# Sparse attention layer: unscaled probabilities turned by a matmul with a diagonal of factors

## Chip, cores and metric

The kernel runs on one core of one Trainium2 chip. The metric is the time of one execution on the device in microseconds, the median over several runs.

## The reference

One inference step of a decoder with two layers, on a prompt of 512 positions and on 8 samples that each add one position to 1024 past ones. Layer 0 is a Mamba-2 mixer, layer 1 native sparse attention (NSA) with 16 heads in 4 key/value groups and three branches: compressed keys, selected blocks, sliding window. The change lies in layer 1, in the selected and the window branch of the prompt. With 512 positions all blocks are selected and the window holds all, so both are causal attention over their own keys and values:

```
s_s = jnp.einsum('bqgrd,bgqksd->bgrqks', qg, k_sel) + tab[...]
p_s = masked_softmax(s_s, ok_s)          # e / sum(e)
o_s = jnp.einsum('bgrqks,bgqksd->bqgrd', p_s, v_sel)
...
mixed = jnp.einsum('btchd,bthc->bthd', o * jax.nn.silu(z), gate)
y = x + mixed.reshape(bsz, t, NSA_WIDTH).astype(x.dtype) @ w_out
```

So each probability is its exponential times two factors of its query and head: one over the sum, and the gate of the branch. All data are float32.

## The kernel before

The five engines run their own programs, written out by hand and tied by semaphores. After layer 0 comes the prompt's part of layer 1, the function `turn(i)` of each engine, once for each key/value group i of 0 to 3. Groups 1 and 2 (on VectorE 0 to 2) are passes of a loop on the chip, so counts and addresses there come from registers.

A group begins with what is left of its projections, compressed keys and the compressed branch. Then comes a loop over k, 16 steps (`NK`) and two or three more for what trails. A step is one pair of heads (hp), one branch (r) and one block of 128 queries (a), in this order, a running fastest; the two heads e = 0, 1 of it are units u = 2k + e. The keys of a step are n = (a + 1) x 128, as the attention is causal. What happens to a step, with the line of the profile:

- TensorE computes the scores of step k (L1706), queries by keys, into one of three banks of PSUM.
- VectorE adds the bias from `strip` and takes the row's maximum in one instruction (L1970, which reads its accumulator afterwards), into one of four tiles `s_sb`, and negates the maximum (L1975).
- ScalarE takes the exponential in place (L1831) and the row's sum into `den`.
- In its pass k + 1 VectorE takes the reciprocals of both sums (L1956) and scales the exponentials in place by the reciprocal and the gate `gtok` (L1958), one instruction for each head, and posts `n_ready`.
- In pass k + 1 TensorE turns the scaled probabilities, block of 128 keys by block, from `s_sb` into bank 5 (e = 0) or 6 (e = 1) of PSUM. The helper `tr` (L328) issues a transpose, with `s_sb` stationary and the identity moving; its records show as L328, together with all others of the helper.
- In pass k + 2 VectorE (e = 0, L1949) and ScalarE (e = 1, L1823) copy the turned blocks to `p_block`. TensorE may fill a bank again only when it is copied (`pt_dve`, `pt_act`).
- After every fourth step TensorE multiplies by V (L1723), all four blocks of queries at once, and VectorE multiplies by the SiLU gate and adds (L1941, L1942).

In pass k TensorE's order is: scores of k; pieces of the next group's projections (`PIECES`, L1591 and L1601, at 12 of the 16 steps); the product with V, where one is due; the turning of step k - 1. In group 3, which has no next group, `first_sequence` puts preparations of the samples' attention behind the turning at steps 2, 3, 6, 8, 10 and 12 (transposes of page keys, L328, and the hidden layer, L1217). ScalarE's order in pass k is: the copy of step k - 2; the exponentials of step k; copies of projections (L1758, L1763) or, in group 3, of turned pages (L1212) and a SiLU (L1224) that needs a table load. VectorE's order is: product with V's gate; copy of step k - 2; reciprocals and scaling of step k - 1; bias and maximum of step k; sums of projections (L1882) and of weights (L1865 to L1870).

The strips, weights and pages are loaded by SyncE, some copies between tiles by GpSimd; none of their transfers belongs to the scaling or the turning.

Of the kernel before, what the change touches and what calls it, by code (L numbers as in the profile page):

```python
# [13 lines left out]
ALU = mybir.AluOpType  # L14
# [137 lines left out]
class Arena:  # L152
# [5 lines left out]
    def take(self, n):  # L158
        a = self.at
        self.at += n  # L160
        assert self.at <= self.size, (self.at, self.size)
        return self.block[:, a:a + n]
# [18 lines left out]
def _build(nc, io, ctx):  # L181
    stage_sems = []

    def sem(name):
        stage_sems.append(nc.alloc_semaphore(name=name))
        return stage_sems[-1]
# [7 lines left out]
    def sig(name, per=1):  # L194
        return Signal(sem(name), per)
# [1199 lines left out]
    den = take(32)  # L1395
    rden = take(2)

    sum_rows = mixed[:, 6:8].rearrange("p k t -> p (k t)")
# [16 lines left out]
    pt_act, pt_dve, pv_done, of_out = sig("pt_act", UN // 2), sig("pt_dve", UN // 2), sig("pv_done", 4), sig("of_out", 4)  # L1415
    top_done = sig("top_done", UN)
    carrier = sem("carrier2")
    dve_nsa = sig("dve_nsa", 3 + 4 + UN // 2 + 4)
# [24 lines left out]
    with nc.Block() as block:  # L1443
# [113 lines left out]
        def _(pe):  # L1557
# [63 lines left out]
            def turn(i, more=True, first=False):  # L1621
# [71 lines left out]
                for k in range(NK + 2):  # L1693
# [32 lines left out]
                    if 1 <= k <= NK:  # L1726
                        a = step(k - 1)[2]
                        for e in range(2):
# [7 lines left out]
                            for b in range(a + 1):  # L1736
                                mm = tr(psum[:, 5 + e, b * P:(b + 1) * P], s_sb[v % 4][:, b * P:(b + 1) * P], P)
                            mm.then_inc(pt_full.sem, 1)
# [15 lines left out]
        def _(act):  # L1754
# [10 lines left out]
            def turn(i, more=True, first=False):  # L1765
# [49 lines left out]
                act.wait_ge(z2_ready.sem, z2_ready.at(i, 1))  # L1815
                for k in range(NK + 2):
                    if k >= 2:
                        a = step(k - 2)[2]
# [39 lines left out]
        def _(dve):  # L1858
# [27 lines left out]
            def turn(i, more=True):  # L1886
# [49 lines left out]
                for k in range(NK + 3):  # L1936
# [14 lines left out]
                    if 1 <= k <= NK:  # L1951
                        hp, r, a = step(k - 1)
                        v = 2 * (k - 1)
                        n = (a + 1) * P
                        dve.wait_ge(p_ready.sem, p_ready.at(i, v + 2))
                        s.link(nc.vector.reciprocal(rden, den[:, v:v + 2]))  # L1956
                        for e in range(2):
                            s.post(nc.vector.tensor_scalar(s_sb[(v + e) % 4][:, 0:n], s_sb[(v + e) % 4][:, 0:n], rden[:, e:e + 1],  # L1958
                                                           gtok[:, a, bass.ds(i * 4 + 2 * hp + e, 1), 1 + r],
                                                           ALU.mult, ALU.mult), n_ready)  # L1960
                    if k < NK:
# [711 lines left out]
```

## Time and profile before

| | |
|---|---|
| median of 3 runs | 1551.28 us (1545.27 to 1551.9) |
| profiled execution | 1555.97 us, span 1554.4 us |
| TensorE (PE) busy | 1401.5 us, 90% of the span |
| VectorE (DVE) busy | 821.0 us, 53% |
| ScalarE (ACT) busy | 525.3 us, 34% |
| granted clock of TensorE, mean | 0.948 |
| sparse loops of groups 0 to 3 begin at about | 782.6, 911.4, 1042.6, 1164.6 us |

Times in the profile are counted from the start of the span. PEld is TensorE's load of stationary operands, which overlaps its matmuls. The ends of matmuls are modelled, so the time from one group of records to the start of the next is the better measure of a pitch. A clock of 1.00 is 2.4 GHz, 0.50 is 1.2 GHz. In a timeline several instructions of a kind are one row, with their count behind the x.

### The profile page before, as it was taken

To read this page: it belongs to the slowest core of one execution; us is meant where nothing else is said; L and a number is where in the kernel's file an instruction comes from. 1 tells how busy PE (TensorE), PEld (TensorE's weight loads), DVE (VectorE), ACT (ScalarE), POOL (GpSimd) and SP (SyncE) were. 2 spreads that over 40 slices of the span, in tenths; PEclk is the share of its full clock that TensorE was granted. 3 is DMA by queue.
4 is the path that set the end of the run, shared out by engine and by line. 5 is a ranking of instruction groups with operands and counts; after the bars stand their busy time and mean duration, and the time that the engine had idled before them with its cause. 6 is when DMAs were issued, how large, how long until landed. Compare 5 with 4: busy or idle time off the path is not lost. (4 is left out here: it accounts for less than half of the span.)

```text
span 1554.4 us, 22902 instructions
## 1 busy us (share of the span) xinstructions
PE 1401.5 (90%) x7776; PEld 1089.0 (70%) x7776; DVE 821.0 (53%) x2026; ACT 525.3 (34%) x968; POOL 106.5 (7%) x147
## 2 busy tenths in 40 slices
PE   6979989999989788989999899899877789999998
PEld 2868778778877677868866777676564566677676
DVE  2137577668568710143368267447717446556553
ACT  4132442442443211110333323323335434444412
POOL 0011121121121100001000000000000000000000
PEclk7989999999999989989999999899878889999999
DMA  6065555556445419022510620521143066676501
GB/s 185 4 190 164 167 174 155 174 177 199 138 166 165 141 55 250 22 61 58 140 42 25 140 69 1 122 69 41 46 107 99 9 166 170 173 193 176 192 13 55
DMA packets 143208, 182.25 MB, mean 117 GB/s; under 512 B 46964, under 2 KB 104748, under 8 KB 142780
## 3 DMA queue, kind: packets, MB, share of 16 engines
q1 hardware_dynamic: 131768, 141.31, 31.8%
q0 software_dynamic: 11344, 39.79, 9.2%
q8 instruction: 45, 0.74, 0.2%
q14 instruction: 51, 0.42, 0.1%
HBM read 158.93 MB, written 26.52 MB: 119 GB/s over the span
## 5 line engine op out<-in xcount | busy, mean ns | idle before, releaser
L275 PE MATMUL psum<-arena 128*128 128x260 f32 x1536 | 353.0, 387 | 8.4 <-DMA arena<-in_ssd_w_in 8.4
L275 PEld LDWEIGHTS psum<-arena 128*128 128x128 f32 x1536 | 290.6, 191 | 57.3 <-DMA arena<-in_ssd_w_in 8.8
L1591 PE MATMUL psum<-arena 128*128 128x260 f32 x1120 | 264.1, 391 | 3.8 <-PEq L191 2.5
L328 PE MATMUL psum<-arena 128*128 128x128 f32 (+10 forms) x1372 | 189.2, 280 | 76.6 <-DVE arena L1958 32.3
L1591 PEld LDWEIGHTS psum<-arena 128*128 128x128 f32 x1120 | 210.1, 191 | 49.5 <-issue 12.4
L328 PEld LDWEIGHTS psum<-arena 128*128 128x128 f32 (+10 forms) x1372 | 147.8, 143 | 132.7 <-issue 41.9
L1831 ACT ACTIVATE arena<-arena 128x128 f32<-128x128 f32 (+3 forms) x128 | 71.9, 562 | 161.4 <-DVE arena L1975 156.7
L1882 DVE TENSOR_TENSOR arena<-psum,arena 128x260 f32<-128x260 f32 x100 | 42.7, 427 | 149.0 <-PE psum L1591 148.0
L1217 PE MATMUL psum<-arena 128*128 128x252 f32 x512 | 118.5, 385 | 1.8 <-ACT arena L1212 1.8
L1217 PEld LDWEIGHTS psum<-arena 128*128 128x128 f32 x512 | 95.8, 192 | 15.3 <-ACT arena L1212 2.4
L1077 PE MATMUL psum<-arena 128*128 128x260 f32 x400 | 92.1, 394 | 4.8 <-PEq L600 4.8
L1077 PEld LDWEIGHTS psum<-arena 128*128 128x128 f32 x400 | 78.6, 197 | 18.2 <-issue 5.5
L903 DVE SCALAR_TENSOR_TENSOR arena<-arena 128x512 f32<-128x512 f32 x96 | 71.7, 747 | 22.6 <-ACT arena L812 18.3
L1970 DVE CUSTOM_DVE_ANT_0 arena<-psum,arena 128x128 f32<-128x128 f32 (+3 forms) x128 | 62.4, 488 | 20.9 <-issue 14.2
L283 ACT ACTIVATE arena<-psum 128x520 f32<-128x520 f32 x48 | 28.9, 601 | 117.6 <-PE psum L275 117.5
L1706 PE MATMUL psum<-arena 64*128 64x128 f32 (+3 forms) x256 | 59.4, 495 | 0.7 <-DVE arena L1932 0.7
L2070 PE MATMUL psum<-arena 128*128 128x256 f32 (+1 forms) x256 | 58.7, 386 | 0.0
L1958 DVE TENSOR_SCALAR arena<-arena 128x128 f32<-128x128 f32 (+3 forms) x128 | 51.5, 444 | 8.5 <-DVE arena L1956 7.9
L1124 DVE TENSOR_TENSOR arena<-psum,arena 128x520 f32<-128x520 f32 x8 | 5.6, 700 | 94.2 <-PE psum L1077 94.2
L2070 PEld LDWEIGHTS psum<-arena 128*128 128x128 f32 x256 | 47.8, 190 | 7.5 <-issue 0.4
L1723 PE MATMUL psum<-arena 128*64 128x512 f32 (+3 forms) x256 | 46.8, 516 | 4.4 <-issue 2.1
L925 DVE SCALAR_TENSOR_TENSOR arena<-arena 128x520 f32 (+1 forms) x16 | 24.2, 1549 | 47.8 <-ACT arena L870 47.8
(301 smaller groups left out, 1676.5 us busy)
## 6 DMA issues: line engine op xcount, KB each, us to landing
arena<-in_cache_kv SPq DMA_DIRECT2D x128, 256.0 KB, 4.5
arena<-in_ssd_w_in SPq DMA_DIRECT2D x16, 1024.0 KB, 5.4
arena<-in_nsa_w_in SPq DMA_DIRECT2D x16, 1024.0 KB, 5.3
arena<-scr_rows POOLq DMA_DIRECT2D x16, 520.0 KB, 6.7
arena<-in_ssd_w_in SPq DMA_DIRECT2D x16, 512.0 KB, 5.5
arena<-scr_rows POOLq DMA_DIRECT2D x8, 1024.0 KB, 6.6
arena<-in_state_ssm POOLq DMA_DIRECT2D x16, 512.0 KB, 6.4
arena<-scr_bc SPq DMA_DIRECT2D x16, 512.0 KB, 4.7
```

Of the source, the lines that this page charges most:

```text
L275: mm = nc.tensor.matmul(psum[:, b + h, 0:HALF], w[:, k, n % 2 * P:(n % 2 + 1) * P], xn[:, k, h * HALF:(h + 1) * HALF], start=(k == 0), sto ...
L328: return nc.tensor.transpose(out, in_, ident[0:k, 0:k])
L903: nc.vector.scalar_tensor_tensor(act_[:, c, 0:SEQ], raw[:, c, k:k + SEQ], w, act_[:, c, 0:SEQ], ALU.mult, ALU.add)
L1077: mm = nc.tensor.matmul(psum[:, n % 2 * 2 + h, 0:HALF], rooms[n // 2 % 2][:, k, n % 2 * P:(n % 2 + 1) * P], src[:, k, h * HALF:(h + 1) * H ...
L1217: mm = nc.tensor.matmul(out, w1[:, t, j, :], kct_s[:, t, j % 8, :, j // 8:j // 8 + NCS], start=(j == 0), stop=(j == 15))
L1591: mm = nc.tensor.matmul(half_bank(bank), w[:, k, :], x[:, k, :], start=(k == 0 and m in (0, 1, 3, 4)), stop=(k == 3), skip_group_check=m i ...
L1706: nc.tensor.matmul(psum[:, 2 + u % 3, 0:n], qT[lo, hp, a * P:(a + 1) * P], kd[lo, r, 0:n], start=True, stop=True).then_inc(s_full.sem, 1)
L1723: mm = nc.tensor.matmul(psum[e * 64:e * 64 + 64, 7, b * P:SEQ], vtok[:, b, 1 + r, DH:P], p_row(e, b), start=(b == 0), stop=(b == 3))
L1831: nc.scalar.activation(s_sb[u % 4][:, 0:n], s_sb[u % 4][:, 0:n], ACT.Exp, bias=ntop[:, u:u + 1], accum_out=den[:, u:u + 1]).then_inc(p_rea ...
L1958: s.post(nc.vector.tensor_scalar(s_sb[(v + e) % 4][:, 0:n], s_sb[(v + e) % 4][:, 0:n], rden[:, e:e + 1], gtok[:, a, bass.ds(i * 4 + 2 * hp ...
L1970: nc.vector.tensor_tensor_reduce(out=s_sb[u % 4][:, 0:n], in0=psum[:, 2 + u % 3, 0:n], in1=strip[:, 2 * hp + e, n - 1::-1], scale=1.0, sca ...
L2070: mm = nc.tensor.matmul(psum[:, bank, 0:T - FH if half else FH], w_out[n // 4][:, k, n % 4 * P:(n % 4 + 1) * P], mixed[:, k, cols], start= ...
```

## The change

VectorE no longer scales the exponentials. It multiplies the two reciprocals of a step by the two gates, one instruction on 128 x 2, into a new tile `rgate`, and posts `rgate_done`. ScalarE, at the start of its pass k, waits for that and writes for each head a diagonal: a copy of the identity, 128 x 128, scaled by the head's column of `rgate`, into one of four new tiles `scaled_one`; these post `n_ready`. TensorE turns the unscaled exponentials by a matmul in place of the transpose: `s_sb` is stationary as before, the diagonal is the moving operand, so that the factors come in with the turning. The new tiles take 544 more columns of SBUF. Nothing else differs.

```diff
--- before.py
+++ after.py
@@ -1394,6 +1394,9 @@
     ntop = take(32)
     den = take(32)
     rden = take(2)
+    rgate = take(32)
+
+    scaled_one = [take(P) for _ in range(4)]
 
     sum_rows = mixed[:, 6:8].rearrange("p k t -> p (k t)")
     w_sums = [room.rearrange("p (k n) -> p k n", k=4) for room in (sum_rows[:, 0:512], sum_rows[:, 512:1024], take(512))]
@@ -1414,6 +1417,7 @@
     s_full, s_out, p_ready, n_ready, pt_full = (sig(n, UN) for n in ("s_full", "s_out", "p_ready", "n_ready", "pt_full"))
     pt_act, pt_dve, pv_done, of_out = sig("pt_act", UN // 2), sig("pt_dve", UN // 2), sig("pv_done", 4), sig("of_out", 4)
     top_done = sig("top_done", UN)
+    rgate_done = sig("rgate_done", UN // 2)
     carrier = sem("carrier2")
     dve_nsa = sig("dve_nsa", 3 + 4 + UN // 2 + 4)
     NK = UN // 2
@@ -1734,7 +1738,8 @@
                                 w = pt_act if e else pt_dve
                                 pe.wait_ge(w.sem, w.at(i, k - 1))
                             for b in range(a + 1):
-                                mm = tr(psum[:, 5 + e, b * P:(b + 1) * P], s_sb[v % 4][:, b * P:(b + 1) * P], P)
+                                mm = nc.tensor.matmul(psum[:, 5 + e, b * P:(b + 1) * P], s_sb[v % 4][:, b * P:(b + 1) * P],
+                                                      scaled_one[v % 4], start=True, stop=True)
                             mm.then_inc(pt_full.sem, 1)
                     if not more:
                         first_sequence(k)
@@ -1814,6 +1819,12 @@
                     copy(i + 1, 1, 1)
                 act.wait_ge(z2_ready.sem, z2_ready.at(i, 1))
                 for k in range(NK + 2):
+                    if 1 <= k <= NK:
+                        act.wait_ge(rgate_done.sem, rgate_done.at(i, k))
+                        act.sem_inc(carrier, 1)
+                        for v in (2 * k - 2, 2 * k - 1):
+                            nc.scalar.activation(scaled_one[v % 4], ident, ACT.Copy, scale=rgate[:, v:v + 1])\
+                                .then_inc(n_ready.sem, 1)
                     if k >= 2:
                         a = step(k - 2)[2]
                         v = 2 * (k - 2) + 1
@@ -1951,13 +1962,10 @@
                     if 1 <= k <= NK:
                         hp, r, a = step(k - 1)
                         v = 2 * (k - 1)
-                        n = (a + 1) * P
                         dve.wait_ge(p_ready.sem, p_ready.at(i, v + 2))
                         s.link(nc.vector.reciprocal(rden, den[:, v:v + 2]))
-                        for e in range(2):
-                            s.post(nc.vector.tensor_scalar(s_sb[(v + e) % 4][:, 0:n], s_sb[(v + e) % 4][:, 0:n], rden[:, e:e + 1],
-                                                           gtok[:, a, bass.ds(i * 4 + 2 * hp + e, 1), 1 + r],
-                                                           ALU.mult, ALU.mult), n_ready)
+                        s.post(nc.vector.tensor_tensor(rgate[:, v:v + 2], rden, gtok[:, a, bass.ds(i * 4 + 2 * hp, 2), 1 + r],
+                                                       ALU.mult), rgate_done)
                     if k < NK:
                         hp, r, a = step(k)
                         n = (a + 1) * P
```

## Rows read from the trace of the kernel before

**Rows 1.** Busy time by engine in stretches: start:end, length, engines, clock, DMA share, GB/s.

```profile
782.60:851.10 68.50, 67.20 (x344) 47.06 (x342) 52.83 (x172) 24.76 (x75) 2.07 (x4) 1.00 0.08 24
851.10:864.20 13.10, 8.02 (x35) 4.37 (x34) 6.71 (x22) 4.29 (x11) 2.20 (x4) 0.74 1.14 227
911.40:981.70 70.30, 68.83 (x345) 48.28 (x343) 52.90 (x173) 24.77 (x75) 2.06 (x4) 0.98 0.08 24
...
1164.60:1246.20 81.60, 63.15 (x306) 40.64 (x304) 49.37 (x172) 36.65 (x94) 0.00 (x0) 0.84 0.20 55
...
858.00:859.00 1.00, 1.00 (x6) 1.00 (x7) 0.25 (x2) 0.00 (x0) 0.00 (x0) 0.50 1.09 205
```

**Rows 2.** Waits of TensorE, 782.6 to 851.1 us: total, times, longest.

```profile
PE psum L328 <- DVE arena L1958: 1.3, 2, 1.1
```

**Rows 3.** Groups of TensorE's matmuls by shape, 782.6 to 851.1: busy us, mean ns.

```profile
L328 PE MATMUL psum<-arena 128*128 128x128 f32 x66 | 10.4, 284 | 1.3 <-DVE arena L1958 1.3
...
L1706 PE MATMUL psum<-arena 64*128 64x128 f32 x16 | 2.9, 322 | 0.0
```

**Rows 4.** Timeline of TensorE in layer 0: start us, length us, count.

```profile
110.62 1.47 PE L328 MATMUL psum<-arena 128*128 128x128 f32 x12
111.94 1.06 PE L726 MATMUL psum<-arena 128*128 128x128 f32 x8
112.83 3.68 PE L275 MATMUL psum<-arena 128*128 128x260 f32 x16
```

**Rows 5.** Timeline of all engines at step 3 of group 0.

```profile
796.54 0.15 DVE L1956 RECIPROCAL arena<-arena 128x2 f32<-128x2 f32 x1
796.86 0.87 DVE L1958 TENSOR_SCALAR arena<-arena 128x384 f32<-128x384 f32 x2 [0.17 <-DVE arena L1956]
...
797.39 0.93 PE L328 MATMUL psum<-arena 128*128 128x128 f32 x6
```

**Rows 6.** Groups of VectorE and of ScalarE by shape, 780 to 1245: busy us, mean ns.

```profile
L1975 DVE TENSOR_SCALAR arena<-arena 128x1 f32<-128x1 f32 x128 | 19.7, 154 | 4.4
...
L1831 ACT ACTIVATE arena<-arena 128x128 f32<-128x128 f32 x32 | 12.9, 402 | 38.4 <-DVE arena L1975 37.3
...
L1823 ACT ACTIVATE arena<-psum 128x128 f32<-128x128 f32 x16 | 4.3, 272 | 23.6 <-PE psum L328 23.6
```

**Rows 7.** Timeline of all engines in the tail of group 0.

```profile
853.01 0.17 DVE L1956 RECIPROCAL arena<-arena 128x2 f32<-128x2 f32 x1
...
853.35 0.89 DVE L1958 TENSOR_SCALAR arena<-arena 128x384 f32<-128x384 f32 x2 [0.17 <-DVE arena L1956]
...
853.91 0.93 PE L328 MATMUL psum<-arena 128*128 128x128 f32 x6 [1.36 <-DVE arena L1958]
...
855.07 0.72 ACT L1831 ACTIVATE arena<-arena 128x512 f32<-128x512 f32 x1 [1.82 <-DVE arena L1975]
...
856.90 0.17 DVE L1956 RECIPROCAL arena<-arena 128x2 f32<-128x2 f32 x1 [0.42 <-ACT arena L1831]
...
857.83 1.57 PEld L328 LDWEIGHTS psum<-arena 128*128 128x128 f32 x8 [3.23 <-DVE arena L1958]
857.83 1.97 PE L328 MATMUL psum<-arena 128*128 128x128 f32 x8 [2.99 <-DVE arena L1958]
...
859.84 0.60 ACT L1823 ACTIVATE arena<-psum 128x512 f32<-128x512 f32 x1 [2.60 <-PE psum L328]
...
860.54 3.77 PE L1723 MATMUL psum<-arena 128*64 128x512 f32 x16 [0.73 <-issue]
```

**Rows 8.** The page's part 5, costliest groups: busy us, mean ns, idle before.

```profile
L1958 DVE TENSOR_SCALAR arena<-arena 128x128 f32<-128x128 f32 (+3 forms) x128 | 51.5, 444 | 8.5 <-DVE arena L1956 7.9
```

**Rows 9.** Waits of TensorE in group 3, 1164.6 to 1246.2 us.

```profile
PE psum L328 <- DVE arena L1958: 14.9, 11, 2.8
```

**Rows 10.** Timeline of all engines in group 3, around step 12.

```profile
1215.66 1.28 ACT L1224 ACT_TABLE_LOAD   x1
...
1216.48 0.66 PE L328 MATMUL psum<-arena 128*128 128x128 f32 x4 [2.07 <-DVE arena L1958]
```

## The prediction

> **What bounds the kernel now.** I read the stretches first. In the sparse layer of the prompt there are four key/value groups, each with a loop of 16 steps over (head pair, branch, block of 128 queries). In groups 0 to 2 TensorE also runs the next group's projections between the steps: from the first scores to the last of these it is busy 67.20 of 68.50 us in group 0 and 68.83 of 70.30 in group 1, at a granted clock of 1.00 and 0.98, nearly all of it the 2.4 GHz level; VectorE is busy 52.83 and ScalarE 24.76 in the first of them [rows 1]. So TensorE sets the pace there, and what VectorE does is covered. The rest of group 0, the tail of 13.10 us, has TensorE busy 8.02, and group 3, which has no next group, 63.15 of 81.60 [rows 1]: there the chain through VectorE and ScalarE shows. In the waits of TensorE for the first stretch the scaling that the change removes (L1958) appears with 1.3 us in two waits [rows 2]. That is about all that a faster VectorE can return in it.
>
> **What a turned block costs on TensorE.** This decides the case, so I counted records against the code. In that first stretch the code turns the probabilities of steps 0 to 13, for two heads (a + 1) blocks each: 2 + 4 + 6 + 8 three times, and 2 + 4, makes 66 blocks; the trace has 66 records of L328 with this shape [rows 3]. One record per transpose. The scores of the four steps with 128 keys are 8 calls of matmul, and the trace has 16 records of them [rows 3]. A matmul on these f32 operands is two instructions, a transpose is one. The same shape, 128 x 128 onto 128 x 128, occurs both ways in the other layer: 12 transposes take 111.94 - 110.62 = 1.32 us to the next start, 0.110 each; the 4 matmuls of L726 are 8 records and take 112.83 - 111.94 = 0.89 us, 0.111 per record and 0.222 per block [rows 4]. The change turns its blocks with a plain matmul, probabilities stationary and the diagonal moving, so the same shape: each block goes from 0.110 to 0.222 us, 0.111 more. The four groups have 4 x 80 = 320 blocks, so 35.5 us of TensorE at the full clock.
>
> A rule speaks against this change, and more harshly. The rows give a factor of 2 between the two forms. The Trainium skill (TensorE: Matmul & The Clock Gate, Terms) says that trn2's transpose mode is 4 times faster for FP32; by that a block would cost 0.333 us more. The trace agrees in sign but not in size, and the sum below stands on the rows.
>
> **The parts.**
> 1. *Steps 0 to 12 of groups 0 to 2.* 62 blocks behind each of which the next matmul waits: 62 x 0.111 = 6.9 us per group, nothing to hide it.
>
> 2. *New wait on ScalarE.* At each step ScalarE now waits for the factors before it writes two diagonals, copies the odd head's previous turned blocks and does the exponentials; product copies and, in group 3, the transposed page copies stand in the same queue. Take step 3 of group 0: the reciprocal starts at 796.54, the scaling at 796.86 and TensorE's transposes at 797.39, 0.85 after the reciprocal [rows 5]. After the change VectorE issues a multiply of 128 x 2 instead; its nearest row is L1975's 128 x 1, 0.154 us. A diagonal is 128 x 128 on ScalarE: between the copy out of PSUM, 0.272, and the exponential with its sum, 0.402 [rows 6]. I take 0.30, nearer the copy as nothing is accumulated, and 0.20 more for the second behind it. Then the even head can go 0.32 + 0.15 + 0.04 + 0.30 + 0.04 = 0.85 after the reciprocal, just as now, and the odd head some 0.5 later or more, since it also needs ScalarE's copy of the previous blocks, which now stands behind the diagonals. Mostly that is covered by projections. I put 0.7 us per group for the uncovered places (the first step, steps 3, 7 and 11, and the product with V that wants the late copy); bounds 0 and 2.
>
> 3. *The tail of groups 0 to 2.* Removed are scalings of 0.89 us (step 14) out of VectorE's chain from reciprocal, 853.01, to the next exponential, 855.07 [rows 7]; 0.15 comes in, so 0.74 less, of which some 0.65 stays, because ScalarE's two diagonals and copy (0.48 + 0.04 + 0.5 + 0.38 = 1.4 after the reciprocal; 0.38 for 256 columns lies between 0.272 for 128 and 0.60 for 512) end at about the same moment. The step before gives about 0.4. So the last reciprocal, 856.90 [rows 7], comes 1.05 earlier. The last 8 transposes run at the lower level, as the clock is 0.50 there, 1.2 GHz [rows 1]: their weight loads take 1.57 / 8 = 0.196 us each [rows 7]. Eight more instructions cost 1.57 at that level. Sum -1.05 + 1.57 = +0.5 before ScalarE's copy, 0.60, and the product with V [rows 7].
>
> 4. *VectorE's own saving.* 128 scalings, 51.5 us [rows 8], against 64 multiplies of 0.15, 9.6 us: 42 us less busy. It is worth what parts 2 and 3 say, since TensorE waited for it only there and in group 3.
>
> 5. *Group 3.* TensorE waited 14.9 us for L1958 in 11 waits [rows 9], so here the chain does gain, some 0.5 us in steps with nothing between. But six of the turnings (34 blocks) stand ahead of other work on TensorE that delays the next scores: 34 x 0.111 = 3.8 us, more in the part at the lower clock. And ScalarE's queue now delays the turning: at step 12 its table load begins at 1215.66 and the transposes start at 1216.48 [rows 10]; the diagonals would come behind the load's 1.28 us and the SiLU. Such places (also the product with V that waits for the late copy, and the exponentials behind a second table load) are worth some 2 us. 3.8 + 2 + 2 for the tail and the lower clock - 3 of chain makes about +5; bounds 0, if the idle 18 us swallow all, and +12, if none of 80 blocks is hidden and a third of them runs at 0.196.
>
> No transfer is added or moved; a later TensorE only moves the weight loads behind its products by the same amount.
>
> Sum: 3 x (6.9 + 0.7 + 0.5) + 5 = 29.3 us. The profiled execution took 1555.97 us with a span of 1554.4, which lies 4.7 us above the median of the three runs, 1551.28; it should come to about 1585, and the median to 1551.3 + 29.3 = **1580.6 us**, 1.9% slower.
>
> **The rivals.**
> - *A block stays one instruction* (not slower). If this matmul, with a diagonal as moving operand, went through TensorE in 0.110 us as the transposes do, 62 x 0.111 and the tail's 1.57 vanish: 3 x (0.7 - 1.05) = -1 us, and group 3 with -3 of chain and +2 of ScalarE's queue -1: about 1549 us. The place is the turning itself; a cost of 2 / 320 = 0.006 us per block already tips it. For it: a record of either kind has the same pitch [rows 4]. Against it: every matmul counted has two records [rows 3, 4]. 9 in 100, of which 3 with a gain above 0.5%.
> - *The clock no longer falls in the tails.* TensorE is idle two short times instead of one long one and busy longer between. At the 2.4 GHz level the last turning would take 16 x 0.111 = 1.8 us, where it now takes 1.97, so the tail is at -1.1 instead of +0.5, and the product with V, 3.77 now [rows 7], would save another 1.4: 3 us per group, 9 in all, and up to 5 in group 3: 1566 us. Against it: the clock fell although 0.93 us of transposes (853.91) stood between the idle times, and of the 3.0 us of idle time behind them [rows 7] some 2 remain. 8 in 100.
> - *The transposes lose a factor of 4.* Then a block costs 0.333 more: 62 x 0.333 = 20.6 us per group, 8 x 3 x 0.196 - 1.05 = 3.7 in each tail, 0.7 of waits and 12 in group 3: 1551 + 3 x 25 + 12 = about 1638 us. It is the rule of the Trainium skill named above; rows 4 speak against it, since the shape is the same. 4 in 100.
>
> **How the numbers follow.** My forecast has 79 in 100; the three rivals 21. The measurement of this kernel can tell about 0.5%, 7.8 us, from no change. Slower by more: 79 + 8 + 4 = 0.91; within: 0.06; faster by more: 0.03. For the range: below, group 3 at 0, the tails at -2.5 and no waits give 3 x 4.4 = +13, and the second rival lies there too, so 1562; above, waits of 2 and a tail of 1.5 with +12 in group 3 give 3 x 10.4 + 12 = +43, so 1594. The first and the third rival lie outside with 13 in 100.
>
> **What would show it.** On TensorE a new group of 640 records of 128 x 128 onto 128 x 128, 0.11 each to the next start, and 320 fewer of L328. Loop stretches of groups 0 to 2 of 75 to 77 us with TensorE as busy as now. VectorE some 42 us less busy, ScalarE 30 to 40 more. First exponentials after the reciprocal 0.3 to 0.6 us sooner in the tails, the last turning sooner by 1 us and longer by 1.6. ScalarE's copies of the odd head late by 0.5 to 1 us. I am wrong if the new group has 320 records or a pitch of half of this, or if the loop stretches keep their 68.5 us.

## The result and the profile after

The changed kernel takes 1568.49 us, the median of four runs (1565.13 to 1570.89); the kernel before took 1551.59 on the same chip. The ratio is 1.0103, with an interval of 1.0068 to 1.0138: 17 us slower. The profiled execution took 1566.14 us with a span of 1564.6, at a mean granted clock of 0.961 where it was 0.948. The two profiled executions differ by 10.2 us only, as the one of before took 4.4 us more than the median above and this one 2.3 less.

The first lines are the page's totals of busy time and, from its part 5, the groups of the new matmul and the new diagonals (busy us, mean ns, idle before).

```profile
PE 1416.9 (91%) x8096; PEld 1118.9 (72%) x8096; DVE 779.4 (50%) x1962; ACT 561.8 (36%) x1096; POOL 106.6 (7%) x147
...
L1741 PE MATMUL psum<-arena 128*128 128x128 f32 x640 | 90.1, 289 | 26.0 <-ACT arena L1826 25.9
L1826 ACT ACTIVATE arena<-arena 128x128 f32<-128x128 f32 x128 | 44.3, 394 | 119.3 <-DVE arena L1967 119.3
```

320 blocks have become 640 records, as the count of [rows 3] had it. VectorE is 41.6 us less busy, ScalarE 36.5 us more. A diagonal takes 0.394 us, as much as an exponential of the same shape [rows 6], and not the 0.30 that I took from the copy out of PSUM.

Next come four stretches of the changed kernel, in the columns of [rows 1]: the loop of group 0, its tail, the tail of group 1, and the loop of group 3 (from its first scores to its last ones).

```profile
776.20:851.15 74.95, 73.48 (x410) 54.87 (x408) 46.50 (x163) 33.12 (x105) 2.06 (x4) 1.00 0.08 22
851.15:861.43 10.28, 7.09 (x49) 4.84 (x48) 4.27 (x15) 4.93 (x13) 2.07 (x4) 1.00 1.14 243
...
984.36:1000.00 15.64, 7.15 (x49) 4.68 (x49) 5.66 (x17) 4.92 (x13) 2.07 (x4) 1.00 1.06 207
...
1171.27:1245.05 73.78, 60.14 (x339) 44.45 (x337) 36.78 (x144) 39.73 (x111) 0.00 (x0) 0.89 0.23 61
```

The loop of group 0 is 6.45 us longer than the 68.50 of [rows 1], and TensorE is busy for 6.28 us of that. Its tail is 2.82 us shorter than 13.10, and the granted clock in it is 1.00, the 2.4 GHz level, where it was 0.74. The tail of group 1 is 15.64. In the profile of before the same stretches, from last scores to the next group's first product, took 14.08 in groups 1 and 2, and the whole sparse part (first matmul of the compressed branch's output, L1690 before and L1694 now, in group 0 to the end of group 3) 468.1 us against 484.5 now, 16.4 more.

The wait in the loop of group 0, by the groups of TensorE's instructions there, and step 3 of that group in the timeline of all engines:

```profile
L1741 PE MATMUL psum<-arena 128*128 128x128 f32 x132 | 18.0, 281 | 1.5 <-ACT arena L1826 1.5
```

```profile
790.62 0.16 DVE L1966 RECIPROCAL arena<-arena 128x2 f32<-128x2 f32 x1
790.93 0.17 DVE L1967 TENSOR_TENSOR arena<-arena 128x2 f32<-128x2 f32 x1 [0.15 <-DVE arena L1966]
791.22 0.69 ACT L1826 ACTIVATE arena<-arena 128x128 f32<-128x128 f32 x2 [0.99 <-DVE arena L1967]
...
791.68 1.60 PE L1741 MATMUL psum<-arena 128*128 128x128 f32 x12
```

From reciprocal to turning are 1.06 us where [rows 5] had 0.85. All waits in this loop come to 1.5 us, and were 1.3 [rows 2]: the new chain is nearly hidden.

The tail of group 0, all engines, answers to [rows 7]:

```profile
855.29 0.17 DVE L1966 RECIPROCAL arena<-arena 128x2 f32<-128x2 f32 x1 [0.42 <-ACT arena L1842]
...
855.89 0.69 ACT L1826 ACTIVATE arena<-arena 128x128 f32<-128x128 f32 x2 [0.63 <-DVE arena L1967]
...
856.34 2.05 PE L1741 MATMUL psum<-arena 128*128 128x128 f32 x16 [1.75 <-ACT arena L1826]
...
858.43 0.60 ACT L1834 ACTIVATE arena<-psum 128x512 f32<-128x512 f32 x1 [1.47 <-PE psum L1741]
...
859.13 2.38 PE L1727 MATMUL psum<-arena 128*64 128x512 f32 x16 [0.73 <-issue]
```

The last scores begin at 851.15, so the last turning comes 5.19 us behind them; it was 857.83 - 851.14 = 6.69 [rows 7]. Its 16 records take 2.05 us, hardly more than the 8 of before (1.97), and the product with V takes 2.38 instead of 3.77.

In group 3 TensorE now waits for the diagonals where it waited for the scaling [rows 9]: the line from its waits, 1167 to 1260 us, and the timeline at step 12 [rows 10].

```profile
PE psum L1741 <- ACT arena L1826: 14.0, 9, 3.0
```

```profile
1224.56 1.28 ACT L1224 ACT_TABLE_LOAD   x1
...
1225.86 0.47 ACT L1224 ACTIVATE arena<-psum,arena 128x252 f32<-128x252 f32 x1
1226.22 0.68 ACT L1826 ACTIVATE arena<-arena 128x128 f32<-128x128 f32 x2
...
1226.67 3.78 PE L1741 MATMUL psum<-arena 128*128 128x128 f32 x16 [3.00 <-ACT arena L1826]
```

Here the diagonals stand behind the table load and the SiLU, and TensorE waits 3.00 us. The 16 records then take 3.78, the 1.2 GHz level.

One thing has no counterpart before. TensorE's timeline where its program loop jumps back, from the last product with V of group 1 to the first product of group 2:

```profile
992.55 2.37 PE L1727 MATMUL psum<-arena 128*64 128x512 f32 x16 [0.87 <-ACT arena L1834]
1000.00 4.36 PE L1595 MATMUL psum<-arena 128*128 128x260 f32 x11 [5.08 <-issue]
```

It stands still for 5.08 us with nothing to wait for that the profile shows. That is the 15.64 of the tail of group 1; without it that tail would be 10.56.

### The profile page after: what moved, and what is told of

It reads as the page before. It is cut to its first block and busy times, and to the rows that moved or that the text cites. A ratio compares the mean times of both kernels' runs of the same rounds, so it can differ in the third digit from the quotient of the medians.

```text
span 1564.6 us, 23654 instructions
## 1 busy us (share of the span) xinstructions
PE 1416.9 (91%) x8096; PEld 1118.9 (72%) x8096; DVE 779.4 (50%) x1962; ACT 561.8 (36%) x1096; POOL 106.6 (7%) x147
## 5 line engine op out<-in xcount | busy, mean ns | idle before, releaser
L275 PEld LDWEIGHTS psum<-arena 128*128 128x128 f32 x1536 | 288.9, 190 | 55.8 <-DMA arena<-in_ssd_w_in 8.3
L1595 PEld LDWEIGHTS psum<-arena 128*128 128x128 f32 x1120 | 210.5, 192 | 55.3 <-issue 17.2
L328 PE MATMUL psum<-arena 128*128 128x128 f32 (+9 forms) x1052 | 134.1, 272 | 38.2 <-ACT arena L867 8.1
L328 PEld LDWEIGHTS psum<-arena 128*128 128x128 f32 (+9 forms) x1052 | 107.8, 139 | 66.9 <-issue 25.2
L1741 PEld LDWEIGHTS psum<-arena 128*128 128x128 f32 x640 | 81.0, 197 | 49.4 <-ACT arena L1826 32.6
L1741 PE MATMUL psum<-arena 128*128 128x128 f32 x640 | 90.1, 289 | 26.0 <-ACT arena L1826 25.9
L1217 PEld LDWEIGHTS psum<-arena 128*128 128x128 f32 x512 | 95.5, 191 | 15.1 <-ACT arena L1212 2.4
L1077 PEld LDWEIGHTS psum<-arena 128*128 128x128 f32 x400 | 79.0, 198 | 18.4 <-issue 5.5
L1826 ACT ACTIVATE arena<-arena 128x128 f32<-128x128 f32 x128 | 44.3, 394 | 119.3 <-DVE arena L1967 119.3
L1978 DVE CUSTOM_DVE_ANT_0 arena<-psum,arena 128x128 f32<-128x128 f32 (+3 forms) x128 | 62.9, 492 | 45.2 <-PE psum L1710 33.8
L1710 PE MATMUL psum<-arena 64*128 64x128 f32 (+3 forms) x256 | 54.1, 495 | 0.7 <-DVE arena L1943 0.7
L2078 PEld LDWEIGHTS psum<-arena 128*128 128x128 f32 x256 | 47.8, 190 | 7.6 <-issue 0.4
```

Of the source, the lines that this page charges most:

```text
L275: mm = nc.tensor.matmul(psum[:, b + h, 0:HALF], w[:, k, n % 2 * P:(n % 2 + 1) * P], xn[:, k, h * HALF:(h + 1) * HALF], start=(k == 0), sto ...
L328: return nc.tensor.transpose(out, in_, ident[0:k, 0:k])
L1077: mm = nc.tensor.matmul(psum[:, n % 2 * 2 + h, 0:HALF], rooms[n // 2 % 2][:, k, n % 2 * P:(n % 2 + 1) * P], src[:, k, h * HALF:(h + 1) * H ...
L1217: mm = nc.tensor.matmul(out, w1[:, t, j, :], kct_s[:, t, j % 8, :, j // 8:j // 8 + NCS], start=(j == 0), stop=(j == 15))
L1595: mm = nc.tensor.matmul(half_bank(bank), w[:, k, :], x[:, k, :], start=(k == 0 and m in (0, 1, 3, 4)), stop=(k == 3), skip_group_check=m i ...
L1710: nc.tensor.matmul(psum[:, 2 + u % 3, 0:n], qT[lo, hp, a * P:(a + 1) * P], kd[lo, r, 0:n], start=True, stop=True).then_inc(s_full.sem, 1)
```

## The experiments

Twelve kernels were run beside the kernel before. Each ratio is to runs of the kernel before on the same chip, whose medians were 1550.20 to 1554.24 us; it is not the quotient of the two medians. Theory: each block's second record costs TensorE some 0.1 us, and little else changes. Rivals: the new wait on ScalarE costs it; or the kind of instruction does (a plain matmul against a transpose), by its length or through the clock.

| kernel | median us | ratio to before | interval |
|---|---|---|---|
| changed kernel again | 1568.41 | 1.0108 | 1.0073 to 1.0142 |
| changed, turned by transposes | 1552.54 | 1.0002 | 0.9983 to 1.0020 |
| before, turned by matmul with identity | 1569.76 | 1.0108 | 1.0075 to 1.0141 |
| before, each transpose twice | 1567.94 | 1.0105 | 1.0065 to 1.0146 |
| changed, TensorE's loop written out | 1560.12 | 1.0038 | 1.0019 to 1.0058 |
| changed, no diagonals, transposes | 1537.44 | 0.9900 | 0.9866 to 0.9933 |
| changed, no diagonals, matmul with identity | 1559.33 | 1.0050 | 1.0032 to 1.0068 |
| before, tails filled | 1547.24 | 0.9950 | 0.9932 to 0.9969 |
| scaling split over two engines | 1555.01 | 1.0002 | 0.9984 to 1.0019 |
| before, longer program | 1554.24 | 1.0020 | 0.9998 to 1.0041 |
| factors behind V | 1526.75 | 0.9841 | 0.9812 to 0.9870 |
| factors behind V, filled | 1528.18 | 0.9832 | 0.9802 to 0.9862 |

### The changed kernel again

No edit.

> The changed kernel again. 1565 to 1571 us. In its first profile TensorE stood still for 5.1 us at the start of group 2, where its loop jumps back, with SyncE's queue held up at the same time. If that comes from the jump of a longer loop body, it is there again, 3 us or more; if it was chance, the gap is under 0.5 us and the time is 5 to 7 us below the slower of the runs.

It repeats the result, and the standstill too: the tail of group 1 is 15.57 us, those of groups 0 and 2 are 10.29 and 10.48. So the standstill belongs to the kernel and is no accident of one execution.

### Second record, or the kind of instruction?

Three edits of the turning. In the changed kernel, the transpose put back behind the diagonals (which are written and waited for, and not used):

```diff
-  mm = nc.tensor.matmul(psum[:, 5 + e, ...], s_sb[v % 4][...], scaled_one[v % 4], start=True, stop=True)
+  mm = tr(psum[:, 5 + e, ...], s_sb[v % 4][...], P)
```

> The changed kernel, but TensorE turns with the transpose again, one instruction per block; VectorE's factors and ScalarE's diagonals are still made and waited for, so the factors are left out of the result. Theory (the loss is the second instruction of each block): loop stretches of groups 0 to 2 back from 75 to 68.5 to 69.5 us, group 3 some 3 us shorter, 1545 to 1553 us in all. Rival (ScalarE's queue with the diagonals makes the loss): 1560 us or more, loops of 72 us or more. On the clock: TensorE's last idle time in a tail would be about 2.4 us, between the 3.0 of before and the 1.75 of the changed kernel; if the clock falls there, a tail takes 12 to 13 us, if not, about 9.5.

In the kernel before, a plain matmul with the identity as moving operand:

```diff
-  mm = tr(psum[:, 5 + e, ...], s_sb[v % 4][...], P)
+  mm = nc.tensor.matmul(psum[:, 5 + e, ...], s_sb[v % 4][...], ident, start=True, stop=True)
```

> The kernel before, with VectorE's scaling, but TensorE turns by a plain matmul with the identity as moving operand; nothing else. Theory: loops of groups 0 to 2 longer by 62 x 0.111 = 6.9 us each, group 3 by 4 to 7 us, the tails between -3 and +1 each, 1570 to 1580 us. Rival (ScalarE's queue makes the loss, the second instruction costs little): within 5 us of before. If it is the matmul, as a kind of instruction, that keeps the clock up in the tails, the tails stand at a clock of 1.00; if it is the short idle time, which is here about 2.5 us, they fall to 0.50 as before.

In the kernel before, the same transpose issued twice:

```diff
+  tr(psum[:, 5 + e, ...], s_sb[v % 4][...], P)
   mm = tr(psum[:, 5 + e, ...], s_sb[v % 4][...], P)
```

> The kernel before, but each block is turned twice by the same transpose: two records per block without a plain matmul. Theory: as the run with the identity within 3 us, loops 75 to 76 us. Rival (the plain matmul itself is slower than two transposes): 5 us or more below that run. The clock in the tails tells whether transposes hold it as matmuls do: alike in both runs if only the idle time counts.

With transposes the whole loss is gone (1.0002); with a second record of either kind on the old kernel it is all there (1.0108 and 1.0105, the changed kernel's 1.0108). The loop of group 0 takes 74.42 us with the matmul and 73.86 with two transposes, where it was 68.54:

```profile
778.57:852.99 74.42, 73.28 (x411) 54.93 (x409) 53.77 (x175) 25.01 (x76) 2.06 (x4) 1.00 0.08 22
773.30:847.16 73.86, 72.72 (x410) 53.32 (x408) 53.71 (x175) 24.91 (x76) 2.06 (x4) 1.00 0.08 22
```

So the number of records costs it, and the kind hardly does.

In group 3 a second record costs nothing that these profiles show. The group's loop and its tail, first in the kernel before, then with the matmul by the identity:

```profile
1164.67:1233.07 68.40, 54.61 (x272) 36.08 (x270) 43.13 (x153) 32.36 (x83) 0.00 (x0) 0.86 0.23 65
1233.07:1248.88 15.81, 8.48 (x36) 4.59 (x35) 7.62 (x23) 4.29 (x11) 0.04 (x1) 0.78 0.00 1
...
1177.84:1248.31 70.47, 60.63 (x339) 44.96 (x337) 43.63 (x155) 32.73 (x84) 0.00 (x0) 0.88 0.23 64
1248.31:1262.02 13.71, 7.16 (x50) 4.87 (x49) 7.29 (x20) 4.16 (x11) 0.04 (x1) 1.00 0.00 0
```

Together they take 84.21 and 84.18 us, and 82.59 with two transposes: the loop is longer, the tail shorter at a higher clock. (The changed kernel's two profiles differ by 3.0 us there, 87.54 and 84.55, so smaller differences say nothing.) In the changed kernel with transposes they take 89.73, not the 3 us less than the changed kernel that I had expected; that profile is of the slowest of its ten executions, 1559.71 us.

The tails tell more. TensorE in the tail of group 0, with transposes behind diagonals:

```profile
856.75 1.38 PE L328 MATMUL psum<-arena 128*128 128x128 f32 x8 [2.19 <-ACT arena L1825]
858.86 3.76 PE L1727 MATMUL psum<-arena 128*64 128x512 f32 x16 [0.73 <-DVE arena L1959]
```

And with two transposes per block on the kernel before:

```profile
853.46 3.04 PE L328 MATMUL psum<-arena 128*128 128x128 f32 x16 [2.40 <-DVE arena L1959]
857.23 4.21 PE L1723 MATMUL psum<-arena 128*64 128x512 f32 x16 [0.73 <-issue]
```

In this tail neither the second record alone (idle 2.40 us before the last turning, product with V 4.21, clock of the tail 0.76) nor the new chain alone (2.19, 3.76, 0.85) keeps the clock at 1.00. Both together do in the changed kernel (1.75, 2.38): the records of step 14 last longer and the chain to the last turning is shorter, and between them TensorE's idle time shrinks from 2.99. The other tails of groups 0 to 2 say the same, with one exception. The changed kernel has 1.00 in each; in the three kernels here, with one of the two changes alone, the clock fell in eight of nine. The ninth is the tail of group 1 with two transposes, where the clock held behind the same 2.40 us:

```profile
989.20 1.96 PE L328 MATMUL psum<-arena 128*128 128x128 f32 x16 [2.40 <-DVE arena L1959]
992.03 2.38 PE L1723 MATMUL psum<-arena 128*64 128x512 f32 x16 [0.87 <-ACT arena L1824]
```

In group 3 the matmul by the identity alone holds it as well (1.00, shown above), and two transposes do not (0.79). So the length of that idle time alone does not settle it.

### What the two other engines contribute

The changed kernel without ScalarE's diagonals; the turning waits for VectorE's factors, which are not applied. Once with transposes, once with the matmul by the identity:

```diff
-  pe.wait_ge(n_ready.sem, n_ready.at(i, v + 1))
+  pe.wait_ge(rgate_done.sem, rgate_done.at(i, k))
...
-  nc.scalar.activation(scaled_one[v % 4], ident, ACT.Copy, scale=rgate[:, v:v + 1]).then_inc(n_ready.sem, 1)
```

> The changed kernel with transposes, and without ScalarE's diagonals and its wait: TensorE waits for VectorE's factors alone, which are left out of the result. This is VectorE's saving by itself. Theory: loops of groups 0 to 2 at 68 to 69 us, tails 9 to 11.5 us, group 3 some 3 to 6 us below before: 7 to 14 us below before, while the run with diagonals and transposes came out level with before, so that ScalarE's part costs all of that. Rival (the saving is worth nothing because another wait takes its place): within 3 us of before.

> The changed kernel, but the matmul has the plain identity as its moving operand and ScalarE writes no diagonals; the factors are left out. Theory (costs add up: 17 us for the second record per block, 15 us for ScalarE's diagonals, a gain of 15 us for the scaling that VectorE no longer does): 1554 us, ratio 0.998 to 1.002 of before. Rival (with the second record TensorE bounds group 3 too, and what the other two engines do is hidden behind it): as the changed kernel, ratio 1.008 to 1.011.

With transposes the kernel is 1% faster than before: VectorE's relief alone is worth about 16 us (1553.42 before on that chip against 1537.44), more than the 7 to 14 that I expected, though the tails, which I expected at 9 to 11.5 us, took 12.10 to 12.73. The diagonals give nearly all of it back: 1552.54 with them (on another chip), 1537.44 without. Their price shows in group 3, and with about 2 us in each of the loops of groups 0 and 2. TensorE's longest sums of waits in group 3, first with the diagonals, then without:

```profile
PE psum L328 <- ACT arena L1825: 16.6, 10, 3.4
```

```profile
PE psum L328 <- DVE arena L1960: 10.7, 9, 2.2
```

The loop of group 3 takes 73.62 us with them and 62.96 without:

```profile
1162.35:1235.97 73.62, 57.99 (x273) 36.17 (x271) 36.61 (x143) 39.68 (x111) 0.00 (x0) 0.82 0.22 62
1152.26:1215.22 62.96, 51.73 (x273) 34.70 (x271) 35.48 (x140) 31.93 (x83) 0.00 (x0) 0.89 0.26 73
```

The granted clock is lower in the first, so part of the 10.66 us may belong to that one execution.

With the matmul neither theory holds: 1.0050, between the 1.00 of a sum of costs and the 1.008 of the rival. The standstill can explain part of the gap of 5.3 us. At the jump back TensorE stands still again, in this kernel's timeline:

```profile
990.78 2.37 PE L1727 MATMUL psum<-arena 128*64 128x512 f32 x16 [0.87 <-ACT arena L1828]
998.72 3.83 PE L1595 MATMUL psum<-arena 128*128 128x260 f32 x8 [5.57 <-issue]
```

Without these 5.57 us, 1559.33 would be 1553.8, as the sum has it. But the 17 us in that sum come from kernels that stand still there themselves (1.49 and 4.34 us on the old kernel), so only some 1 to 4 of the 5.57 are new, and the rest of the gap stays open. Nor do the parts simply add: here the clock stays at 1.00 in the tails (10.03 us in group 0), and it doesn't with transposes (12.58, clock 0.73). The diagonals cost 9 us on top of the matmul (1568.41 - 1559.33), and 15 on top of transposes.

### The standstill

TensorE's groups 1 and 2 of the changed kernel written out, in place of a loop on the chip:

```diff
-  with pe.Fori(1, G - 1) as i:
-      turn(i)
+  turn(1)
+  turn(2)
```

> The changed kernel, but TensorE's program has groups 1 and 2 written out instead of a loop over them. Theory: the standstill of 5.1 to 5.3 us at the start of group 2, there in both profiles of the changed kernel, is the jump back of a loop body that has grown by 160 matmuls and their weight loads; without the jump it is under 0.6 us, and the lower clock behind it is gone as well: 5 to 7 us less, 1561 to 1564 us. Rival (a transfer is late there, weights or strips): the standstill stays, 1566 to 1571 us.

The standstill is gone; the same place in its timeline:

```profile
994.11 2.37 PE L1727 MATMUL psum<-arena 128*64 128x512 f32 x16 [0.73 <-issue]
996.41 5.54 PE L1595 MATMUL psum<-arena 128*128 128x260 f32 x24
```

The kernel is 8.3 us faster than with the loop by the medians (1560.12 against 1568.41, on two chips; the ratios 1.0038 and 1.0108 give 11). The tail of group 1 shows 15.57 - 10.28 = 5.3 of it, and the way from there to the loop of group 2 some 0.5 more; I found no place for the rest. The standstill appears in the four kernels whose loop has a second record per block: 5.08 us in the changed kernel, 1.49 with the matmul on the old kernel, 4.34 with two transposes, 5.57 without diagonals. In these four the page counts 56 packets of the queue of instructions q8, in the kernel before and in the others with one record per block and a loop 45 or 46, and with the loop written out 53. The second record adds 80 matmuls and 80 weight loads to a group, 160 instructions (not 160 matmuls, as the expectation above has it). So I lengthened TensorE's program of the old kernel alone by as many:

```diff
+  if k < NK:
+      for _ in range(10):
+          pe.sem_inc(carrier, 1)
```

> The kernel before with 160 more instructions in TensorE's program of each group, ten in each step, that only count a semaphore up and compute nothing. Theory (TensorE stands still where its program loop jumps back because the pass of the loop has grown in instructions, whatever these do): the queue of instructions has about 56 packets in place of 45, and TensorE stands still for 1.5 to 5.6 us between the last product with V of the first pass of the loop and the first product of the next group. The increments themselves may cost some microseconds per group. Rival (it is the second record of each block, the transfers that land at that point, or something else that the longer matmuls move): 45 packets, and no standstill there, as in the kernel before.

Half of it came. The page has the packets, the timeline no standstill:

```profile
q8 instruction: 56, 0.92, 0.2%
```

```profile
991.17 4.53 PE L1726 MATMUL psum<-arena 128*64 128x512 f32 x16 [0.87 <-ACT arena L1826]
995.85 5.67 PE L1591 MATMUL psum<-arena 128*128 128x260 f32 x24
```

So 160 more instructions in a pass bring the packets, whatever they do, but length alone is not enough for the standstill. It went away with the jump, as the written-out program shows; what else it needs stays open. SyncE is held up at the same place: its first transfer from `scr_f` there takes 3.80 us in the changed kernel and 2.99 to 3.62 in the other three, where it takes 0.92 in the kernel before, 0.91 with the loop written out and 1.01 with the longer program. (It takes 2.02 without diagonals and with transposes, where TensorE does not stand still.) Whether one thing holds up both engines is not shown.

### The tails of the kernel before, filled

Seven matmuls in step 15 of groups 0 to 2, whose results nobody reads: two before the turning of step 14, five behind it.

```diff
+  if more and k == 15:
+      fill(2)        # and fill(5) behind the turning
...
+  for j in range(n):
+      nc.tensor.matmul(half_bank(0), ident, xn[:, j, 0:HALF], start=True, stop=True)
```

> The kernel before, with seven more matmuls per group whose results nobody reads: at step 15, two ahead of the turning of step 14 and five behind it, in groups 0 to 2. Theory (the clock falls in the tails because TensorE stands idle, and what the changed kernel won back there it won by that): the tails keep a clock of 0.95 to 1.00, last turning 1.04 instead of 1.97 us, last product with V 2.37 instead of 3.8 to 4.5, tails 10.5 to 11.5 instead of 13 to 14: 6 to 9 us less. Rival (it is not idleness, or the filling is in the way): clock as before, or tails as long as before, within 3 us of before or slower.

TensorE in the tail of group 0, and that tail as a stretch:

```profile
850.00 2.36 PE L1697 MATMUL psum<-arena 128*128 128x260 f32 x10
853.16 1.11 PE L328 MATMUL psum<-arena 128*128 128x128 f32 x8 [0.80 <-DVE arena L1968]
855.01 2.37 PE L1729 MATMUL psum<-arena 128*64 128x512 f32 x16 [0.73 <-DVE arena L1959]
...
846.46:857.31 10.85, 9.03 (x49) 5.76 (x49) 6.67 (x22) 4.29 (x11) 2.20 (x4) 1.00 1.09 229
```

Matmuls whose results nobody reads make the old kernel 0.5% faster: the tails take 10.85 to 11.05 us at a granted clock of 1.00, and the product with V 2.37. So the fall of the clock in the tails comes from TensorE's idleness there and costs 2 to 3 us per group. That is what the changed kernel gains in its tails, by another way.

### Scaling split over two engines

VectorE scales the even head's exponentials, ScalarE the odd head's, in place; transposes as before.

```diff
-  for e in range(2):
-      s.post(nc.vector.tensor_scalar(s_sb[(v + e) % 4][...], ..., rden[:, e:e + 1], gtok[...], ALU.mult, ALU.mult), n_ready)
+  s.post(nc.vector.tensor_tensor(rgate[:, v + 1:v + 2], rden[:, 1:2], gtok[...], ALU.mult), rgate_done)
+  s.post(nc.vector.tensor_scalar(s_sb[v % 4][...], ..., rden[:, 0:1], gtok[...], ALU.mult, ALU.mult), n_dve)
...
+  nc.scalar.activation(s_sb[v % 4][...], s_sb[v % 4][...], ACT.Copy, scale=rgate[:, v:v + 1]).then_inc(n_act.sem, 1)
```

> The kernel before with the scaling split: VectorE scales the even head as before and makes one factor, with which ScalarE scales the odd head in place ahead of its copy; transposes as before. Theory: VectorE's chain is shorter by 0.2 to 0.4 us per step, ScalarE's longer: tails 0.5 to 1 us shorter, loops as before, group 3 between -3 and +2: 1 to 5 us less in all. Rival (ScalarE's queue costs as much as with the diagonals): within 1.5 us of before or slower.

No gain, 1.0002, and not the 1 to 5 us of the theory: tails of 13.00 to 13.24 us at a clock of 0.74, and the loop of group 3 at 71.64, against 68.40 before. VectorE is 16.7 us less busy and ScalarE 30.9 more; that ScalarE's queue takes back what VectorE sheds is my reading, and no wait shown here proves it.

### Factors behind V

The experiments say what a better version must do: one record per block, no diagonals, and less on VectorE between exponential and turning. Both factors belong to a query and a head, so they may stand behind the product with V. The exponentials are turned as they are; once in four steps the factors are spread over 64 columns per head, turned with four transposes, and multiplied into the SiLU gate.

```diff
 # TensorE
-  pe.wait_ge(n_ready.sem, n_ready.at(i, v + 1))
+  pe.wait_ge(p_ready.sem, p_ready.at(i, v + 1))
...
+  for b in range(4):
+      mm = tr(psum[:, FB(w), b * P:(b + 1) * P], factors[:, b * P:(b + 1) * P], P)
 # VectorE, once in four steps, in place of two scalings per step
+  s.link(nc.vector.reciprocal(rden, den[:, 8 * w:8 * w + 8]))
+  s.post(nc.vector.tensor_tensor(factors..., rden... .to_broadcast([P, 4, 2, 64]),
+                                 gtok[:, :, bass.ds(i * 4 + 2 * hp, 2), 1 + r]... .to_broadcast([P, 4, 2, 64]), ALU.mult), rgate_done)
...
+  s.link(nc.vector.tensor_tensor(gated, gated, psum[:, FB(w), :], ALU.mult), zf_done)
```

> The kernel before, with the exponentials turned unscaled by transposes and no diagonals: once for every four steps VectorE writes the factors of the two heads out over 64 columns each (128 x 512), TensorE turns that tile by four transposes, and VectorE multiplies the SiLU gate, which the product with V is multiplied by anyway, by it. Theory (the time lies in TensorE's records and in VectorE's work on the path of group 3): against the kernel without factors, 0.990 of before, 16 transposes more per group, 16 x 0.11 = 1.8 us in each of groups 0 to 2, and 32 instructions of 0.69 more on VectorE, of which 8 lie in group 3, 5.5 us, of which about half shows: 1537 + 5 + 3 = 1545 us, ratio 0.993 to 0.997 of before. Rival (VectorE is hidden, the gain of the kernel without factors came from the missing computation itself or from elsewhere): no gain, ratio 1.00 or above.

> The kernel of the factors behind V, with six matmuls in step 15 of groups 0 to 2 whose results nobody reads (two before and four behind the turning of step 14). Theory (TensorE's idle time before the last turning is what lets its clock fall): the granted clock of the tails is 1.00, the last product with V takes 2.4 us instead of 4.3, each of the three tails is about 2 us shorter than in the kernel without the fill, ratio to it about 0.996, to before 0.989 to 0.993. Rival (the clock follows something else in the tails): the fill adds what it takes or nothing, ratio to the kernel without it 1.000 or above.

It takes 1526.75 us, 1.6% less than before, and beats the kernel without any factors too, which I had not expected. Its stretches, loop and tail (the latter to the end of the product with V) of group 0, loop and tail of group 3:

```profile
778.76:847.23 68.47, 68.45 (x356) 48.53 (x355) 46.27 (x142) 25.24 (x76) 2.06 (x4) 1.00 0.08 24
847.23:856.75 9.52, 7.57 (x39) 3.86 (x38) 5.59 (x16) 3.98 (x11) 2.07 (x4) 0.82 1.00 223
1143.57:1207.17 63.60, 52.85 (x283) 35.84 (x282) 35.71 (x121) 31.81 (x83) 0.00 (x0) 0.90 0.26 72
1207.17:1218.15 10.98, 6.37 (x39) 3.47 (x39) 6.79 (x17) 4.74 (x12) 0.04 (x1) 1.00 0.00 1
```

The sparse part takes 441.3 us, 26.9 less than before. The loops of groups 0 to 2 are as long as before, with the 12 transposes that lie in them added and no wait left (68.45 of 68.47 busy). The tails take 9.52, 8.23 and 8.23 us, as the turning no longer waits for reciprocal and scaling. What it waits for last in the lines below are the copies by VectorE (L1978) and ScalarE (L1846) that free its two banks. TensorE in the tail of group 1:

```profile
976.07 0.66 PE L328 MATMUL psum<-arena 128*128 128x128 f32 x4 [1.48 <-DVE arena L1978]
976.92 1.28 PE L328 MATMUL psum<-arena 128*128 128x128 f32 x8 [0.19 <-ACT arena L1846]
978.28 2.38 PE L1738 MATMUL psum<-arena 128*64 128x512 f32 x16
```

The clock stays at 1.00 there, so the filling had almost nothing left to win: tails of 8.52 to 8.53 us, a ratio of 0.9832 beside 0.9841. That expectation, 0.4% faster than without the filling, failed. In group 0 without filling the clock did fall for part of the tail (0.82, product with V 3.37), with 1.51 us of idle time before the last turning, no more than the 1.75 of the changed kernel, where it stayed. The idle time before the last turning alone does not decide it, here as above.

## Why the prediction was right in sign and 12 us too high

1. **Turned blocks in the loops: right.** 640 records came. 66 more in the loop of group 0 add 6.28 us of busy time, 0.095 each, where I took 0.111. For steps 0 to 12 I had 6.9 us; the loops grew by 6.4 in group 0, by 6.6 in group 2, and by 4.9 in group 1, where the loop of before ran at a clock of 0.98. Two kernels with no other edit than a second record show that this alone makes the loss. The factor between the forms is that of the rows, two: a transpose issued twice costs nearly what one matmul costs (loops of 73.86 and 74.42 us). The factor of 4 that the Trainium skill states for FP32 (TensorE: Matmul & The Clock Gate, Terms) isn't borne out by these runs.
2. **The new wait on ScalarE in the loops: too high.** I put 0.7 us per group; waits grew from 1.3 to 1.5. That is because of the cover by projections, as argued. A diagonal takes 0.394 us, not 0.30.
3. **The tails: the step that failed.** I had +0.5 us: the last reciprocal 1.05 earlier, eight more records 1.57 more, since the clock would be at 1.2 GHz. The last turning came 1.50 sooner after the last scores, and its 16 records took 0.08 longer, as the clock stayed at 2.4 GHz. With the product with V at 2.38 instead of 3.77 the tails came out 2.8 us shorter in group 0 and 3.6 in group 2. This is the second rival, given 8 in 100 and priced at -3 us per group. Of the idle time that I expected, "some 2" us, there were 1.75. I argued from the clock of before that two short idle times would not do; no row of it showed the clock at such a time. With one of the two changes alone the clock fell in eight of nine tails of groups 0 to 2, with both in none.
4. **VectorE's saving: worth more than I said.** It is 41.6 us less busy, as forecast. I called it worth what the waits of parts 2 and 3 say. Alone it is worth 16 us; the diagonals cost 15 in turn, with transposes. That the two nearly cancel, so that the small terms that I had for both did the sum no harm, was luck: I had worked out neither.
5. **Group 3: +5 predicted, +3.3 measured** (87.82 to 91.15 us from its O_c to its end), and +0.3 in the repeated run. That the sum came near is luck, for its terms were mis-sized. For second records I had 3.8 and more; alone they add nothing there (loop and tail 84.18 and 82.59 us, 84.21 before). For the shorter chain I had -3; without scalings and diagonals the group is 6.35 shorter (77.86). For ScalarE's queue I had +2; the diagonals add 9.6 to the matmul without them (87.54 against 77.93), and 6.6 in the repeated run. The place that I named, the table load before the diagonals of step 12, is there with its wait of 3.00 us.
6. **What I had not in the sum:** the standstill at the jump, 5.1 us in the profile and 5.0 in the repeated run.

From profile to profile the loops of groups 0 to 2 add 17.9 us, their tails take away 9.9 without the standstill, which adds 5.1, and group 3 adds 3.3: together the 16.4 of the sparse part, beside 17 measured. The second rival's 1566 us plus the standstill is closer to what happened than the case that I thought likeliest; the range took both in.

## What to carry to other kernels

Count instructions, not only operations: here a transpose is one record per block on f32 and a matmul two, so folding a scaling into the turning doubles the records that the busiest engine spends on it, and moves the scaling only to an engine whose queue has its own late places. A factor that belongs to an output row can stand behind the last sum, where there is a multiply already; then the reciprocal is needed once in four steps and not before each turning. Before a tail is priced, price it at both levels of the clock: the same tail was 13.1 us with idle gaps and 10.9 with matmuls put into them whose results nobody reads.

## What was not expected of the hardware

- TensorE can stand still for 1.5 to 5.6 us where a loop of its program jumps back, with no wait in the trace. In this case it did in the kernels with a loop and a second record per block, and not with the loop written out. 160 more counting instructions in each group took the packets of the instruction queue from 45 to 56, like the second records, but brought no standstill; what sets it off stays open.
- ScalarE needs 0.394 us for a copy of 128 x 128 in SBUF with a factor per row, as long as for the exponential of that shape (0.394 in the same trace; the reading of its sum is a record of its own).
- The granted clock of the same tail went from 0.74 to 1.00 without any change to the product with V, by what TensorE did between the last scores and that product.
